# Weighted rows for the prompt's chunk sums: another place in SBUF, an earlier start, and three quarters of them on VectorE

**Profile.** How to read it: one execution, slowest core, us unless ns; L and a number is a source line. 1 busy time by engine, 2 the same in 40 slices (tenths; PEclk the granted TensorE clock), 3 DMA queues, 4 the chain that set the end, 5 groups by cost and what they waited for, 6 DMA issues and landing times.

```text
span 1123.2 us, 17593 instructions
## 1 busy us (share of the span) xinstructions
PE 1017.9 (91%) x6562; PEld 626.6 (56%) x6562; DVE 592.4 (53%) x1330; ACT 307.9 (27%) x749; POOL 71.8 (6%) x124
## 2 busy tenths in 40 slices
PE   6999999999779999599999997768999799999897
PEld 3567676776544454377565465445555565664443
DVE  3207879776346554999000005348886466656113
ACT  4310000000330231011102114236777443533101
POOL 0000000000000000000000005030000112110000
PEclk9999999999889999799999997768999999999899
DMA  8623565353514366654222102430001857865202
GB/s 323 219 60 124 160 188 158 91 162 115 190 39 112 113 243 233 179 155 127 75 75 75 38 1 76 139 102 1 1 1 56 314 196 267 292 210 174 95 1 84
DMA packets 45727, 147.79 MB, mean 132 GB/s; under 512 B 8393, under 2 KB 20170, under 8 KB 38858
## 3 DMA queue, kind: packets, MB, share of 16 engines
q1 hardware_dynamic: 40522, 129.89, 36.0%
q0 software_dynamic: 5120, 16.78, 4.3%
HBM read 139.63 MB, written 15.27 MB: 138 GB/s over the span
## 4 chain that ended last, share of the span: by engine, by line
PE 71%; DVE 13%; DMA 7%; ACT 4%; issue 4%; SPq 1%; POOL 1%; POOLq 0%; DVEq 0%; ACTq 0%
PE PS L1181 62%; PE PS L1184 10%; DMA arena<-in_ccmp 3%; DVE arena L1811 2%; DVE arena L1812 2%; DVE arena L2074 1%; DMA arena<-in_csel 1%; DMA arena<-in_cmem 1%; DMA arena<-in_wall 1%; DVE arena L2093 1%; ACT arena L1156 1%; ACT arena L1130 1%; DVE arena L1814 1%; DVE arena L1901 1%; DVE arena L1779 1%
## 5 line engine op out<-in xcount | busy, mean ns | idle before, releaser
L1181 PE MATMUL PS<-arena 128*32 128x64 f32 (+18 forms) x5468 | 863.0, 385 | 46.0 <-DVE arena L1822 12.8
L1181 PEld LDWEIGHTS PS<-arena 128*128 128x128 f32 (+6 forms) x5468 | 499.4, 153 | 386.7 <-issue 247.5
L1184 PE MATMUL PS<-arena 128*128 128x128 f32 (+3 forms) x1094 | 172.5, 299 | 51.8 <-ACT arena L831 10.9
L1184 PEld LDWEIGHTS PS<-arena 128*128 128x128 f32 (+3 forms) x1094 | 128.4, 151 | 101.8 <-issue 40.5
L1811 DVE TENSOR_TENSOR arena<-arena 128x2048 f32<-128x2048 f32 x32 | 73.3, 2290 | 20.4 <-DMA arena<-in_ccmp 19.2
L2010 DVE SCALAR_TENSOR_TENSOR arena<-arena 128x576 f32<-128x576 f32 x8 | 5.8, 757 | 129.6 <-ACT arena L1004 129.4
L1812 DVE TENSOR_TENSOR arena<-arena 128x2048 f32<-128x2048 f32 x32 | 73.2, 2286 | 0.0
L1085 ACT ACTIVATE arena<-arena 128x512 f32<-128x512 f32 (+3 forms) x96 | 52.9, 554 | 21.6 <-DVE arena L2074 21.6
L2074 DVE CUSTOM_DVE_ANT_0 arena<-PS,arena 128x512 f32<-128x512 f32 (+3 forms) x96 | 41.5, 488 | 20.0 <-PE PS L1181 20.0
L537 POOL DMA_DIRECT2D arena<-in_csel x64 | 34.5, 539 | 237.3 <-PE PS L1184 112.6
L1970 DVE TENSOR_TENSOR arena<-arena,PS 128x512 f32<-128x512 f32 x16 | 11.0, 688 | 58.9 <-PE PS L1181 58.9
(11 more groups left out here) (184 smaller groups left out, 551.2 us busy)
## 6 DMA issues: line engine op xcount, KB each, us to landing
arena<-in_wall SPq DMA_DIRECT2D x20, 2048.0 KB, 9.3
arena<-in_ccmp SPq DMA_DIRECT2D x128, 256.0 KB, 3.7
arena<-in_csel SPq DMA_DIRECT2D x64, 256.0 KB, 5.6
arena<-in_csel POOLq DMA_DIRECT2D x64, 256.0 KB, 6.0
arena<-in_cmem SPq DMA_DIRECT2D x32, 256.0 KB, 3.6
arena<-in_win SPq DMA_DIRECT2D x8, 1024.0 KB, 10.0
out_win_s<-in_win SPq DMA_DIRECT2D x1, 8064.0 KB
arena<-in_xp SPq DMA_DIRECT2D x1, 2048.0 KB, 16.9
```

The lines of the kernel that those rows point to most:

```text
L1181: return nc.tensor.matmul(out, lhsT, rhs, start=start, stop=stop, skip_group_check=True)
L1184: return nc.tensor.transpose(out, in_, ident[0:in_.shape[0], 0:in_.shape[0]])
```

**Old kernel.**

- median of 3 runs: 1127.68 us (1124.9 to 1129.37)
- profiled execution: 1124.82 us, span 1123.2 us
- TensorE (PE) busy: 1017.9 us, 91%
- VectorE (DVE) busy: 592.4 us, 53%
- ScalarE (ACT) busy: 307.9 us, 27%
- GpSimd (POOL) busy: 71.8 us, 6%
- mean granted clock of TensorE: 0.946

**Task.**

```python
def chunk_partials(kv, pos_w):
    chunks = kv[:, :nck * CMP_STRIDE].reshape(B, nck, CMP_STRIDE, 2, KV_HEADS, HEAD_DIM)
    pw = pos_w.reshape(2, ratio, CMP_STRIDE, HEAD_DIM)
    return jnp.einsum('bcjsgd,smjd->mbcsgd', chunks, pw)

def blocks_from_partials(parts, phi):
    ratio, nck = parts.shape[0], parts.shape[2]
    nc = nck - ratio + 1
    blk = parts[0, :, 0:nc]
    for m in range(1, ratio):
        blk = blk + parts[m, :, m:m + nc]
    blk = jnp.einsum('bnsgd,sde->bnsge', blk, phi)
    return blk[:, :, 0], blk[:, :, 1]

def nsa_prompt(parts, pos, cmp_pos_w, cmp_phi):
    q, kvc, kvs, kvw, gates = nsa_project(*parts, pos)
    kc_blk, vc_blk = blocks_from_partials(chunk_partials(kvc, cmp_pos_w), cmp_phi)
    ...
```

**Patch.**

`PA` and `PB` move to offsets 0 to 4096, the region `W[0]` of the projection weights, which is free once the projections of layer 1 are done. The waits for turn group 11 ahead of the rows go away on both engines; on VectorE that wait now stands behind the rows, ahead of the spreading of the samples' queries. VectorE makes all four tiles of `PA` and the last two of `PB`, GpSimd the first two of `PB`: twelve products and four, in place of eight and eight. TensorE's counts follow.

```diff
-        PA = [at(10240 + 512 * n, 512) for n in range(4)]
-        PB = [at(o, 512) for o in (8192, 8704, 12288, 12800)]
+        PA = [at(512 * n, 512) for n in range(4)]
+        PB = [at(2048 + 512 * n, 512) for n in range(4)]
...
             pool.wait_ge(ms_done, 2)
             pool.wait_ge(roped, 4)
-            pool.wait_ge(r_turned, 11)
-            for p in range(PT):
+            for p in range(2):
                 nc.gpsimd.tensor_tensor(heads(PB[p][:, 0:256]), heads(P1[2][:, p, 256:512]), row_pos("pos1", 0), ALU.mult)
                 nc.gpsimd.tensor_tensor(heads(PB[p][:, 256:512]), heads(P1[3][:, p, 0:256]), row_pos("pos1", 1),
                                         ALU.mult).then_inc(cp_rb, 1)
...
             pe.wait_ge(r_took, 10)
-            pe.wait_ge(cp_ra, NB * NTL + PT)
-            pe.wait_ge(cp_rb, NB * NTL + PT)
+            pe.wait_ge(cp_ra, NB * NTL + PT + 2)
+            pe.wait_ge(cp_rb, NB * NTL + 2)
...
             mem_dve(1, HT)
 
+            dve.wait_ge(ms_done, 2)
+            dve.wait_ge(roped, 4)
+            for rows, name, tiles in ((PA, "pos0", range(PT)), (PB, "pos1", range(2, PT))):
+                for p in tiles:
+                    tt(heads(rows[p][:, 0:256]), heads(P1[2][:, p, 256:512]), row_pos(name, 0), ALU.mult)
+                    tt(heads(rows[p][:, 256:512]), heads(P1[3][:, p, 0:256]), row_pos(name, 1), ALU.mult).then_inc(cp_ra, 1)
             dve.wait_ge(qz_zero, 2)
             dve.wait_ge(r_turned, 11)
-            for p in range(PT):
-                tt(heads(PA[p][:, 0:256]), heads(P1[2][:, p, 256:512]), row_pos("pos0", 0), ALU.mult)
-                tt(heads(PA[p][:, 256:512]), heads(P1[3][:, p, 0:256]), row_pos("pos0", 1), ALU.mult).then_inc(cp_ra, 1)
```

**Forecast.** The prediction took TensorE's 6.40 us wait for GpSimd's last row to lie on the path. Starting the sums 6.1 us earlier plus 1.0 us for clock made 7.1 us, so 1120.6 us, range 1117 to 1125.

**After the run.** The edit saved 1.1% of the run time.

The changed kernel takes 1114.81 us (median of 3, 1114.01 to 1116.14) against 1127.68 us (1124.9 to 1129.37): 12.9 us less, ratio 0.9891, 95% interval 0.9855 to 0.9926.

What follows compares the result with a forecast made beforehand.

Steps and rivals of the forecast that it cites:

- The step that put 6.1 us on the wait: Ahead of the sums: rows made beside TensorE's turns let the sums start at about 735.15, not 741.25, 6.1 us less.
- The split, for which the sum had no term: Rows: GpSimd's four products end at about 731.0, VectorE's twelve at about 734.3, before the turns let it go on.
- The step on the clock: At the sums: full granted clock cuts their 3.65 us to about 1.8; of the 1.8 us gain, 1.0 is counted.
- The step from the sum to a time: Whole kernel: 7.1 us off the time of the kernel before, 1127.68 us, gives 1120.6 us.
- The way to the other side: Prompt attention: clock periods of 0.50 fall there anew, costing 14 us less 6.1, about 1135.5 us; chance of slower 0.04.

**Why the prediction was right in its direction and too small in its size.**

**Main cause of the outcome.** The rows of the chunk sums no longer wait for TensorE's turns of queries and keys, but are made beside them. With this early start alone, and the work still shared half and half between VectorE and GpSimd, the kernel took 1112.54 us, within 0.5 us of the whole change in that session (1113.05 us), beside 1121.79 us for the kernel before. From the end of the memory attention to the end of the prompt's attention the trace went from 148.9 us to 139.0 us, in both. That is 6.1 to 6.2 us of waiting, and 3.8 us in which TensorE runs faster, at a higher granted clock, because it wasn't idle before.

**The step that put 6.1 us on the wait: right.** The prediction let the rows hide behind the turns and named ScalarE's last copy of keys as what then ends last. So it was: the sums started 0.06 us after that copy in the first trace of the changed kernel. In two other traces, of the changed kernel once more and of the early start alone, the turns ran at the speed of before (7.1 us against 7.02). There the sums came 7.4 to 7.5 us after the memory attention in place of 13.6, so 6.1 to 6.2 us earlier. In the first trace they came 5.1 us earlier, since the turns took 8.22 us, at a mean granted clock of 0.64 in place of 0.75. The rows beside them are not the reason: the kernel before with more work for TensorE behind the turns had 8.19 us at 0.64 too, and makes its rows only after the turns.

**The split, for which the sum had no term: right.** The prediction worked out when twelve and four products would end, and gave the split no gain of its own. With the split alone the ratio was 1.0004 (0.998 to 1.0028), and TensorE's idle time fell by 0.53 us. Twelve and four products end 6.0 us after the memory attention (the forecast had 6.6), eight and eight 6.5 us after it; the turns and copies took 7.0 us or more in every trace. A VectorE product took 0.41 us from its start alone and 0.86 us beside GpSimd, with starts 0.78 us apart in place of 0.34. The Trainium skill, "SBUF — State Buffer", section "SBUF: two separate sides", says that the two engines arbitrate for one pair of ports, which an instruction holds for its whole length; on VectorE's side this holds for instructions with two inputs in SBUF, as these have. The trace agrees: the starts of the two alternate in all traces as long as both have products.

**The place by itself: nothing that can be told.** With only the region changed the ratio was 0.9971 (0.994 to 1.0003), and the stretch from memory attention to the end of the prompt's attention took 148.8 us against 148.9.

**The step on the clock: right in kind, mis-sized.** The prediction said that the sums would run at full clock, worth 1.8 us, then counted only 1.0 us of it, for fear that the clock would fall later and slow the small products and first scores. The sums did take 1.93 us in place of 3.65 at a clock of 1.00. The clock did fall later, at 738 us in the first trace, and slowed the small products there by 0.5 us; in the two later traces with the early start they took what they took before. What failed is the price put on the first scores: the clock was at 0.50 around them in every kernel, but for 3 to 5 us in place of about 12. In the first trace the granted clock in their first 10 us was 0.79 in place of 0.50, and the prompt's attention took 124.9 to 125.0 us in place of 127.0, so the scores gained where the prediction had let them lose. The term was 3.3 to 3.8 us (1.2 to 1.7 ahead of the scores and 2.1 behind), not 1.0.

Two runs tie this to the idle time, each with one trace. When the kernel before got seven more products in the idle stretch, its sums took 1.93 us and its attention 125.3 us, and it was faster with more work, ratio 0.9977 (0.9959 to 0.9996). When the changed kernel's rows were held back by more work on VectorE, so that TensorE stood still for 3.12 us, sums (3.61 us) and attention (127.0 us) went back to the times of before, and the kernel took 1118.86 us, ratio 0.9958 (0.9938 to 0.9977). Without a cause that is known, the attention varied by 0.6 us (126.4 us with the split alone), well under the 2.1. The Trainium skill, "TensorE: Matmul & The Clock Gate", section "What's actually happening", puts it as "the default state is throttled, and activity releases the throttle"; these two runs agree, the one by keeping the engine active and the other by taking that away.

**The step from the sum to a time: the larger part of the miss.** The forecast took its 7.1 us from 1127.68 us, the median of three executions, and the measured difference was 12.9 us. The first pair of traces divides it: 8.4 us lie in the stretch that the change acts on. The other 4.5 lie outside it. The kernel before had a profiled execution 2.9 us under its median, the part ahead of the end of the memory attention was 2.5 us shorter in the changed kernel though its instructions are the same, and the part behind the prompt's attention was 0.9 us longer. In eight traces that first part took 722.3 to 727.7 us, and the kernel before was the longest of them. In two later sessions the kernel before had medians of 1121.79 us (23 executions, 1117.03 to 1128.51) and 1123.85 us (19 executions, 1118.5 to 1128.85), while the changed kernel repeated within 1.8 us, 1114.81 and 1113.05 us.

So the base was 4 to 6 us above what the kernel before took later. Why stays open: all three executions of the base were at 1124.9 us or more, where 10 of the 42 later ones were, so it may be chance or a slower session. That the change does nothing outside its stretch was not shown either, as the ratio of the repeated comparison was 0.9897 (0.9869 to 0.9924), which is 8.5 to 14.7 us of 1121.79. Mending the clock term alone would not have been enough: with the 9.9 us of the later traces the same base gives 1117.8 us, still above 1114.81. And from the later base of 1121.79 us, the forecast's 7.1 us would have met 1114.7 us by luck, with the clock term still 2.3 to 2.8 us too small.

**The way to the other side: didn't happen.** The prediction's strongest slower case let the clock's low periods fall on the prompt's attention and cost 14 us. In every trace with the idle time gone, that stretch got shorter, by 1.7 to 2.1 us.

**What to carry to other kernels.**

Ask of work that waits for an engine's result whether it needs that result or only its place in memory; here another region of SBUF let sixteen small products run beside the turns, and how they were shared between two engines made no difference that could be told. Idle time of TensorE on the path can be worth more than its length: here 6.40 us of it carried 3.3 to 3.8 us of slower products behind it, and halving the idle time gave none of that back. Where 0.5% is at stake, a base of three executions that spread by 0.4% is an uncertain starting point; compare stretches of the trace counted from a common event.

**What the runs showed that was not expected.**

- The kernel before got faster when TensorE was given 6.28 us of products that nobody reads, 1120.03 us against 1121.79 us, ratio 0.9977 (0.9959 to 0.9996).
- The loss from idle time was not in proportion to it: with 3.12 us the sums took 3.61 us, with 6.40 us 3.65 us, and with under 0.3 us 1.93 us.
- The clock fell in every kernel around the first scores. What differed was how long it stayed at 0.50 there, 3 to 5 us or about 12.
